# A hybrid decoder layer on 8 cores: part of the norm products on ScalarE and GpSimd, another placing and order of weight loads, and small moves in the order of work

**Trace summary.** How to read it: one execution, slowest core, us unless ns; L and a number is a source line. 1 busy time by engine, 2 the same in 40 slices (tenths; PEclk the granted TensorE clock), 3 DMA queues, 4 the chain that set the end, 5 groups by cost and what they waited for, 6 DMA issues and landing times.

```text
span 1474.0 us, 25277 instructions; the slowest of 8 cores (1463.1 to 1474.0 us)
## 1 busy us (share of the span) xinstructions
PE 1368.5 (93%) x7789; PEld 723.4 (49%) x7789; DVE 869.2 (59%) x1640; ACT 528.8 (36%) x1236; POOL 344.8 (23%) x485
## 2 busy tenths in 40 slices
PE   3899999989779999999899998999999999999994
PEld 1344444334346666665445433454444555665663
DVE  1444454547458767776855647766677655454654
ACT  3201002468333233334567633342433432203024
POOL 1000010001224344443210313444444100100002
PEclk9899999999889999999999999999999999999998
DMA  8853543456857856564456753756563442644513
GB/s 182 222 84 64 81 72 62 86 131 153 183 131 204 217 110 128 124 120 94 90 145 151 182 115 82 148 132 128 130 133 76 73 74 47 105 82 77 121 40 129
DMA packets 107937, 173.60 MB, mean 118 GB/s; under 512 B 26376, under 2 KB 63264, under 8 KB 107808
## 3 DMA queue, kind: packets, MB, share of 16 engines
q0 software_dynamic: 26784, 86.16, 35.8%
q1 hardware_dynamic: 81024, 85.84, 18.8%
HBM read 219.95 MB, written 38.16 MB: 175 GB/s over the span
## 4 chain that ended last, share of the span: by engine, by line
PE 77%; DVE 8%; ACT 4%; issue 4%; DMA 4%; POOL 2%; SPq 0%; DVEq 0%; POOLq 0%; ACTq 0%
PE pd L839 73%; PE pr L839 3%; DVE b_xn L1350 2%; DMA b_x<-xT 2%; DVE b_buf L1350 2%; ACT b_buf L1092 1%; DMA zg_t<-b_buf 1%; ACT L1092 1%; POOL b_buf L1605 1%; ACT b_dec L1092 1%; DVE b_x L1350 1%; POOL b_bca L1605 1%; DMA b_ring<-wst 1%; DVE b_xdt L1347 1%; DVE b_mtok L1350 0%
## 5 line engine op out<-in xcount | busy, mean ns | idle before, releaser
L839 PE MATMUL pd<-b_xn,b_ring 128*128 128x384 bf16 (+2 forms) x4040 | 786.8, 353 | 37.0 <-DVE b_xn L1350 18.5
L839 PEld LDWEIGHTS pd<-b_xn,b_ring 128*128 128x128 bf16 (+1 forms) x4040 | 396.1, 99 | 398.9 <-issue 74.2
L839 PE MATMUL pd<-b_gT,b_ring 128*128 128x384 bf16 (+2 forms) x1800 | 339.3, 346 | 6.2 <-DVE b_x L1350 5.7
L1092 ACT ACTIVATE b_buf<-pd 128x384 f32<-128x384 f32 (+1 forms) x274 | 147.3, 540 | 527.3 <-PE pd L839 493.8
L1350 DVE SCALAR_TENSOR_TENSOR b_buf<-b_buf,pd 128x384 f32<-128x384 f32 (+1 forms) x220 | 133.5, 607 | 289.3 <-ACT b_buf L1092 288.9
L1615 POOL DMA_DIRECT2D b_ring<-wst x186 | 103.9, 559 | 764.8 <-PE pd L839 723.8
L839 PEld LDWEIGHTS pd<-b_gT,b_ring 128*128 128x128 bf16 x1800 | 173.8, 99 | 154.7 <-issue 13.2
L1350 DVE SCALAR_TENSOR_TENSOR b_x<-pd,b_x 128x384 f32<-128x384 f32 (+2 forms) x328 | 191.4, 597 | 85.3 <-PE pd L839 83.9
L1347 DVE TENSOR_TENSOR b_gT<-b_buf,pd 128x384 bf16<-128x384 f32 (+1 forms) x220 | 133.7, 608 | 50.5 <-PE pd L839 37.2
L1350 DVE SCALAR_TENSOR_TENSOR b_xn<-b_x,b_pv,b_rstd 128x384 bf16<-128x384 f32 (+1 forms) x120 | 83.5, 740 | 31.9 <-ACT b_rstd L1092 31.8
L839 PE MATMUL pd<-b_ring,b_xn 128*128 128x512 bf16 x408 | 97.5, 389 | 3.5 <-ACT b_buf L1092 3.5
(11 more groups left out here) (145 smaller groups left out, 1024.6 us busy)
## 6 DMA issues: line engine op xcount, KB each, us to landing
b_ring<-wst POOLq DMA_DIRECT2D x120, 512.0 KB, 6.9
b_ring<-wst POOLq DMA_DIRECT2D x32, 384.0 KB, 5.6
b_ring<-wst POOLq DMA_DIRECT2D x32, 320.0 KB, 4.7
zg_t<-b_buf SPq DMA_DIRECT2D x34, 256.0 KB, 4.1
b_bca<-acum_t SPq DMA_DIRECT2D x17, 512.0 KB, 6.1
b_qkb<-qkb_t SPq DMA_DIRECT2D x17, 384.0 KB, 5.6
b_x<-xT SPq DMA_DIRECT2D x3, 1536.0 KB, 17.5
b_xc<-xc_t SPq DMA_DIRECT2D x17, 256.0 KB, 4.4
```

What stands on the lines that cost most here:

```text
L839: return e.matmul(out, lhsT=lhsT, rhs=rhs, start=start, stop=stop)
L1092: return e.activation(out=out, in_=in_, func=func, **kw)
```

**Starting point.**

- median of 3 runs: 1476.69 us (lowest 1476.36)
- profiled execution: 1475.69 us; span of the slowest core 1474.0 us
- spans of the 8 cores: 1463.1 to 1474.0 us
- PE busy: 1368.5 us (93%), granted clock 0.975
- DVE, ACT, POOL busy: 869.2 (59%), 528.8 (36%), 344.8 us (23%)
- chain that ended last: PE 77%, DVE 8%, ACT 4%, issue 4%, DMA 4%, POOL 2%
- PE busy in 0 to 55 us: 28.3 us; the first product with a loaded weight starts at 21.96 us
- PE busy in 1440 to 1474 us: 13.7 us
- first four weight loads issued: 11.12 us

**Task.**

```python
def _rms(x, w):
    xf = x.astype(jnp.float32)
    out = xf * lax.rsqrt(jnp.mean(xf * xf, axis=-1, keepdims=True) + EPS) * w.astype(jnp.float32)
    return out.astype(x.dtype)

def _swiglu(x, w_up, w_down):
    gate, up = jnp.split(x @ w_up, 2, axis=-1)
    return (jax.nn.silu(gate) * up) @ w_down

# a layer; _mixer holds two recurrences in parallel (SSD and gated linear attention),
# between the products h @ w_in and mixed @ w_out
x = x + 0.5 * _swiglu(_rms(x, g_ffn1), w_ffn1_in, w_ffn1_out)
mix, new_state = _mixer(_rms(x, g_mix), ssd0, conv0, gla0, w_in, ...)
x = x + mix
x = x + 0.5 * _swiglu(_rms(x, g_ffn2), w_ffn2_in, w_ffn2_out)
y = _rms(x, g_final)          # after the layer
```

**Patch.**

- The first weight load waits for nothing (before: the sixth block of x); the second waits for the eighth block of x. The second tile's x (`x1`) is asked for only after the second weights have landed.
- Of the eight N2 products of a norm's tile, two or three (blocks 2, 5, 7) are made in two steps: ScalarE writes x * g into a buffer, between its squares; GpSimd multiplies that by rstd. Some tiles of half 1 keep all, or all but one, on VectorE. In the output norm, blocks 1, 3, 5, 7 of two tiles of half 1 and blocks 1, 4 of the last go this way. Before, GpSimd multiplied all eight blocks of one tile and three of the last by rstd, and ScalarE then multiplied by g.
- A weight load takes the ring place whose reader ends first, not the next in turn.
- In half 1 the first four FA weights, not three, go over all of a tile before the next tile. The sums of one norm move behind a few units of the projection. The `mix` step of a chunk of half 1 comes one slot later.

```diff
-OB_GATES, OB_XBC, OB_END, OB_LAST = (0, 1, 2, 3, 6, 7), (0, 1, 2, 3, 4, 5), (0, 1, 2, 3), tuple(range(8))
+OB_GATES, OB_XBC, OB_END, OB_LAST = (0, 1, 2, 3, 6, 7), (0, 1, 2, 3, 4, 5), (0, 1, 2, 3), (0, 1, 2, 3, 5, 7)
...
+def pooled(j, h, ti):
+    if (j, h) == (0, 0) or (j, h, ti) in ((2, 0, 1), (2, 1, 2)):
+        return (2, 5, 7), (0, 1, 2, 3)
+    if (j, h, ti) in ((1, 0, 1), (1, 1, 2)):
+        return (2, 5), (4, 5)
+    if (j, h) == (0, 1):
+        return ((5,), (3,)) if ti == 2 else ((), ())
+    return (2, 5, 7), (4, 5, 6, 7)
+
+
+def pooled_end(h, ti):
+    if h == 1 and ti in (1, 3):
+        return (1, 3, 5, 7), (4, 5, 6, 7)
+    if ti == 4:
+        return (1, 4), (4, 6)
+    return (), ()
...
-HEAD = [4, 3]
+HEAD = [4, 4]
...
-            part += [("DT", h), q[0], ("GA", h, ti), ("DU", h)] + nxt[:1] + [q[1]] + nxt[1:2]
+            part += [("DT", h), q[0], ("GA", h, ti), ("DU", h)] + nxt[:1] + [q[1]]
...
         if k == 1:
-            out.append(("DE", h))
+            out += nxt[1:2] + [("DE", h)]
...
-            [("mty", p), ("o4b", p)] + ld("v"), [("mtg", p)] + ld("g"), [("mix", p)]]
+            [("mty", p), ("o4b", p)] + ld("v"), [("mtg", p)] + ld("g")] + ([[]] if p in CHUNKS[1] else []) + [[("mix", p)]]
...
+def places(slot_rel):
+
+
+    place, prev, turns = [], [], []
+    holds = [None] * NR
+    for s in range(len(slot_rel)):
+        b = min(range(NR), key=lambda k: (holds[k] is not None, 0 if holds[k] is None else slot_rel[holds[k]], k))
+        place.append(b)
+        prev.append(holds[b])
+        turns.append(1 + (turns[holds[b]] if holds[b] is not None else 0))
+        holds[b] = s
+    return place, prev, turns
+
+
-def spread(order, slots, first_use, last_use):
+def spread(order, prev, first_use, last_use):
 
 
     freed = {}
-    for s in range(len(slots) - NR):
-        freed.setdefault(last_use[s], []).append(s + NR)
+    for s in range(NR, len(prev)):
+        freed.setdefault(last_use[prev[s]], []).append(s)
...
-                def squares(i, h, ti, dst):
+                def squares(i, h, ti, dst, gcol):
                     t0, n, gsl, xsl = xtile(h, ti)
                     for kc in range(8):
                         at.wait_ge("xk%d" % kc if (h, ti) == (0, 0) else xsem[(h, min(ti, NTILE[h] - 1))], 16)
                         at.wait_ge("dv", i["xr"][kc])
                         act(dst(kc), xT[:, kc, gsl], AF.Square).then_inc(sem["ac"], 1)
+                        if kc in i["pooled"]:
+                            b, until, _ = i["pooled"][kc]
+                            if until:
+                                at.wait_ge(*until)
+                            at.wait_ge("pvg", 16)
+                            act(buf[b][:, 0:n], xT[:, kc, gsl], AF.Copy, scale=pv[:, gcol + kc:gcol + kc + 1]).then_inc(sem["ac"], 1)
...
-                def Y2(i, h, ti, kc):
-                    n = xtile(h, ti)[1]
-                    if i["pool"]:
-                        o = buf[i["ob"][0][0]][:, 0:n]
-                        at.wait_ge("pl", i["pl"] + 1)
-                        act(o, o, AF.Copy, scale=pv[:, PV_GF + kc:PV_GF + kc + 1]).then_inc(sem["ac"], 1)
...
                 def WL(s):
                     src, cols = P.slots[s]
                     if s >= NR:
-                        at.wait_ge("pe", P.slot_rel[s - NR])
-                    elif s == 0:
-                        at.wait_ge("xk5", 16)
+                        at.wait_ge("pe", P.slot_rel[P.prev[s]])
+                    elif s == 1:
+                        at.wait_ge("xk7", 16)
                     elif s == 4:
                         at.wait_ge("x1", 16)
-                    e.dma_start(out=slotv(s)[:, 0:cols], in_=wst_d[src, :, 0:cols]).then_inc(sem["w%d" % (s % NR)], 16)
+                    e.dma_start(out=slotv(s)[:, 0:cols], in_=wst_d[src, :, 0:cols]).then_inc(sem["w%d" % P.place[s]], 16)
+
+                def N2(i, j, h, ti, kc):
+                    t0, n, gsl, xsl = xtile(h, ti)
+                    if i["pool"]:
+                        at.wait_ge("ac", max(i["pool"][2], i["rs"]))
+                        at.wait_ge("pe", max(i["sq"], i["xfree"]))
+                        tt(X[:, kc, xsl], buf[i["pool"][0]][:, 0:n], rstd[:, 0:n], ALU.mult).then_inc(sem["gx"], 1)
 
                 def Y2(i, h, ti, kc):
-                    t0, n, gsl, xsl = xtile(h, ti)
+                    n = xtile(h, ti)[1]
                     if i["pool"]:
-                        b, until = i["ob"][0]
-                        if until:
-                            at.wait_ge(*until)
-                        at.wait_ge("ac", i["rs"])
-                        at.wait_ge("dv", i["x"])
-                        tt(buf[b][:, 0:n], xT[:, kc, gsl], rstd[:, 0:n], ALU.mult).then_inc(sem["pl"], 1)
+                        o = buf[i["pool"][0]][:, 0:n]
+                        at.wait_ge("ac", max(i["pool"][2], i["rs"]))
+                        tt(o, o, rstd[:, 0:n], ALU.mult).then_inc(sem["gx"], 1)
...
+                    if (h, ti) == (0, 1):
+                        at.wait_ge("w1", 16)
                     if (h, ti) != (0, 0):
                         c = xtile(h, ti)[2]
                         e.dma_start(out=xT[:, :, c], in_=xv[:, :, c]).then_inc(sem[n], 16)
```

More of the change, by code:

```diff
@@ L430, in __init__ @@
         self.dt_ready, self.dec_ready = {}, {}
-        c = dict(pe=0, ac=0, dv=0, pl=0)
-        turn = dict(ob=0, th=0, sc=0, pa=0)
+        c = dict(pe=0, ac=0, dv=0, pl=0, gx=0)
+        turn = dict(ob=0, th=0, sc=0, pa=0, gb=0)
         self.row_rel, self.room = {}, {}
@@ L441, in __init__ @@
         gread = 0
-        rread = ("dv", 0)
+        rread = {}
         y1pe = 0
@@ L483, in __init__ @@
                 i["xfree"] = max(xread[b] for b in cols_of(h, ti))
-                c["ac"] += 8
+                i["sq"], i["pooled"] = [], {}
+                kcs, bufs = pooled(*u[1:]) if k == "NS" else pooled_end(*u[1:])
+                for kc in range(8):
+                    c["ac"] += 1
+                    i["sq"].append(c["ac"])
+                    if kc in kcs:
+                        take(i, "gb" if k == "NS" else "ob", bufs, ("gx", c["gx"] + 1 + kcs.index(kc)))
+                        c["ac"] += 1
+                        i["pooled"][kc] = i["gb" if k == "NS" else "ob"][-1] + (c["ac"],)
             elif k in ("N1", "Y1"):
-                i["rstd"] = rread
-                i["sq"] = self.at[("NS" if k == "N1" else "YS",) + u[1:]]["ac"]
+                i["rstd"], rread = rread, {}
+                i["sq"] = self.at[("NS" if k == "N1" else "YS",) + u[1:]]["sq"]
                 self.bank_rel.append(("ac", c["ac"] + 1))
@@ L497, in __init__ @@
                 i["xfree"] = max(xread[b] for b in cols_of(h, ti))
-                c["dv"] += 1
-                rread = ("dv", c["dv"])
-                self.xn.setdefault((j, h, ti), []).append(c["dv"])
+                i["pool"] = self.at[("NS", j, h, ti)]["pooled"].get(kc)
+                by = "gx" if i["pool"] else "dv"
+                c[by] += 1
+                rread[by] = c[by]
+                self.xn.setdefault((j, h, ti), []).append((by, c[by]))
             elif k == "Y2":
@@ L504, in __init__ @@
                 i["x"] = self.xready[(h, ti, kc)]
-                take(i, "ob", OB_END if ti < NTILE[h] else OB_LAST, None)
-                i["pool"] = (h, ti) == (1, 1) or (ti == 4 and kc in (1, 4, 7))
+                i["pool"] = self.at[("YS", h, ti)]["pooled"].get(kc)
+                by = "gx" if i["pool"] else "dv"
                 if i["pool"]:
-                    c["pl"] += 1
-                    c["ac"] += 1
-                else:
-                    c["dv"] += 1
-                rread = ("pl", c["pl"]) if i["pool"] else ("dv", c["dv"])
+                    i["ob"] = [i["pool"][:2]]
+                else:
+                    take(i, "ob", OB_END if ti < NTILE[h] + 1 else OB_LAST, None)
+                c[by] += 1
+                rread[by] = c[by]
             elif k == "FA":
@@ L648, in __init__ @@
                 first_use.setdefault(s, u)
-        self.order = spread(self.order, self.slots, first_use, last_use)
+        self.place, self.prev, self.turns = places(self.slot_rel)
+        self.order = spread(self.order, self.prev, first_use, last_use)
         self.total = c
@@ L794, in build @@
         R2b, R3b = Rk[2][:].bitcast(BF16), Rk[3][:].bitcast(BF16)
-        names = ("consts pvg pvec wgk conv init onesb aexp pe ac dv pl stq stx stv stz stg "
+        names = ("consts pvg pvec wgk conv init onesb aexp pe ac dv pl gx stq stx stv stz stg "
                  "ldxc ldqkb ldz ldg lda ldv R gtm decT xsm xsb scT xdt xdtw t2 dST yi yx stm t1 ST STb tz "
@@ L819, in slotv @@
         def slotv(s):
-            return ring[:, (s % NR) * 2048:(s % NR + 1) * 2048]
+            return ring[:, P.place[s] * 2048:(P.place[s] + 1) * 2048]
         xsem = {(0, 0): "x0", (0, 1): "x1", (1, 0): "x2", (1, 1): "x3", (1, 2): "x4"}
@@ L846, in weights @@
                 def weights(s):
```

(54 more changed lines are left out.)

**Outcome.** New time over old: 1.0067, so slower.

The changed kernel takes 1487.25 us (median of four, 1485.62 to 1488.07), where the kernel before takes 1476.69 us measured beside it (median of three, 1476.36 to 1477.28): 1.0067 times as long, 95% interval 1.005 to 1.0085. It is slower by about 10 us, clear of the noise, where 17 us less was forecast. Now and then an execution of any of these kernels falls into a slower state, in which the cores of one die show a lower granted clock and the time is up to 229 us longer; every time given here is of the other executions.

A forecast was written before the change was run, and what follows sets the result against it. TensorE was taken as the bound, busy for 1368.5 of 1474.0 us. Weights 5 + norm products 6 + `mix` 4 + end 4 - sharing 2 = 17 us won, so 1459 us, range 1447 to 1474 us.

The forecast's parts named there:

- The start: Up to TensorE's resumption after the second x tile's squares: early first weight load wins 0 us, at worst 3 us lost.
- the same bytes must land before TensorE can go on: At the start: the same bytes must still land first, x1 now last, so 0 us counted, at worst 3 lost.
- the right chain: At the start: TensorE's banks wait until ScalarE has squared the second x tile, which takes 4.26 us once it lands.
- The stuck GpSimd stream: Norm tiles: GpSimd holds norm products in the stream that also issues weight loads; part of the way to about 1485 us.
- The later `mix`: Recurrence: the later `mix` takes about 4 us of TensorE's 6.9 us wait for `b_mtok`.
- The end: Output norm: of TensorE's 7.17 us wait about 4 us go, with four GpSimd products instead of eight, none followed by ScalarE.
- Norms and weights: Other weight waits, 7.1 us, shrink by about 5 us; of the 18.5 us for norm products about 6 us go.
- sharing: Norm products: VectorE slows beside GpSimd, one product 3.51 us against about 0.74 alone; may eat 2 us.
- all that can be won is idle time of TensorE: Whole kernel: about 105 us of TensorE idle time, and only the part made up of the touched waits, can be won.
- The split of the waits: TensorE's touched waits by totals: 18.5 us for norm products, 14.8 us for weights, 6.9 us for the recurrence's `b_mtok`.
- The forecast's own way to the other side: GpSimd's stream, ScalarE's copies and slower VectorE lose 1 to 2 us per norm tile, x1 3 us later: about 1485 us.

**Why the prediction was wrong.**

The forecast was 1459 us, 17 us less than before; the changed kernel took 1487.25 us, 1.0067 times as long. **The main cause is the start: the second x tile is requested only after the second weights have landed, so it comes later, and everything that hangs on it too.** ScalarE starts on it at 36.9 us in the median of the cores, 28.5 in the kernel before. The landmark here is the second reciprocal root of a norm, which ScalarE takes once this tile is squared and summed: with that one wait taken out, it starts at 41.2 us instead of 52.1 (40.6 in the kernel before), and the median span of the cores falls from 1478.3 to 1469.4 us. The second cause is the empty slot ahead of the `mix` step: with it taken out alone, the recurrence of half 1 takes 282.0 us instead of 289.7, and the kernel 1.0018 times the time of the one before.

- **The start was counted as 0 us, at worst 3 lost; it lost 11.5 us.** The step was that the same bytes must land before TensorE can go on, so the order of the requests hardly matters. It failed twice over. The same bytes needn't land first: with the wait taken out, the tile landed at 27.5 us, ahead of the third and fourth weights (30.4 and 32.9 us), for which nothing waited. And a request that waits for another's completion leaves the DMA engines idle: 0.48 busy from 11 to 17 us against 1.04 before and 0.99 without the wait. In the changed kernel the tile was asked for at 22.8 us, with two weight loads still under way, and took 14 us. Of the 11.5 us, 8.4 are the later tile; 3.1 came after it, 2.1 of them in ScalarE's three copies (0.71 us each, about 0.5 in the forecast). The forecast had the right chain (ScalarE squares the second tile, then frees TensorE's banks), but left out when that tile is asked for, which the diff says.
- **The stuck GpSimd stream was named as a risk and was there, but cost little.** TensorE's longest wait, 17.8 us, ends with a GpSimd product that stood behind a weight load waiting for the second tile. With the two loads moved behind the products the wait went and the second root came only 0.5 us earlier: TensorE then waited 12.1 us for ScalarE, which waited for the same tile. Two engines waited for one transfer, in parallel. About 1.7 us more would have come (an estimate from the next sums, which took 3.57 us there with the clock at its lower level, and 1.89 in the changed kernel). In the Trainium skill, "Perfetto Trace Analysis", section "Tensor Engine Instruction (MATMUL, LD_WEIGHTS)", ACT, DVE and GPSIMD are called strict FIFO; the trace agrees: GpSimd stood 19.2 us at that load, and its three products, which had all they needed from 19.8 us on, ran right behind it, at 38.35 us.
- **The later `mix` was to win 4 us; it lost 7.5.** The wait for `b_mtok` (6.9 us) did go, as forecast. But with one more slot a chunk's mix falls on the third slot of the next chunk, and TensorE's products there wait 0.9 us, eight times, for ScalarE's copy of the mix (7.4 us together); waits for `b_t`, `b_attT` and `b_xdtw` grew besides (9.7 us together, where the old slot has 0.9 for the last and lists none for the other two). The forecast took a wait as time to be had, and did not look at what would meet the moved step.
- **The end was to win 4 us; it won nothing.** The wait of 7.17 us behind GpSimd did go. In its place ScalarE, which now scales blocks between its squares, must have a free buffer first; the four buffers it shares over the tiles are freed by stores, and it waited 10.4 us for these. TensorE's last sums waited 4.23 us behind it. With the 192-token tile between the others left to VectorE, the stretch from the 19th root to the end took 23.7 us instead of 28.9; before the change it took 28.6, so with that one tile left to VectorE the forecast 4 us were there (TensorE's idle time in this stretch: 18.4 us before, 14.3 so).
- **Norms and weights were to win 11 us, less 2 for sharing; about 10.6 us came, but that it fits is luck.** TensorE's waits for weights, 14.8 us, are gone, and the three stretches of norms and projections got 5.7, 3.8 and 1.1 us shorter. Yet TensorE's idle time there, which is what the forecast counted, fell by 3.6, 0.9 and 1.0 us only, 5.5 together. The rest is its busy time, 131.9 to 129.1 and 442.2 to 437.7 us with the same products, in the first of the two at a granted clock of 0.959 instead of 0.933 (median of the cores). The forecast began with the step that all that can be won is idle time of TensorE; over the whole span that idle time grew by 15.6 us, and 7.7 us of busy time went because the clock was at its lower level for 55 us and not 73. So the change lost more than its time shows. Why the clock was granted more stays open. The split of the waits was wrong too: the one for VectorE's norm products, to shrink by 6 us, stayed at 18.7 us (18.5 before). The parts of this gain were not taken apart, but for the free choice of ring places: without it a weight wait of 8.5 us is back and the median span is 3.8 us longer, of which 2.8 us are the granted clock in the recurrence.
- The forecast's own way to the other side came to about 1485 us, near what was measured, and that is luck as well. It lost 1 to 2 us on each norm tile, which the stretches with norms don't show, and had x1 3 us late, where it was 8.4; it had neither the `mix` step nor the buffers.
- With the three losses undone together the kernel took 1464.72 us, 0.989 times the kernel before (0.9849 to 0.9931). So the forecast erred in three terms, each of a part of the change that adds an order: a request after a landing, a step after a slot, a square after a store.

**What to carry to other kernels.**

Before you count a moved load as free, write down when it is requested and what is in flight until then: making one transfer wait for another's landing idled the DMA engines here and put bytes that nothing waited for ahead of those that all waited for. When two engines wait for one event, the wait that the profile lists as longest may be worth nothing; take it away and see what stands behind it. A step moved by one slot to mend a wait must be checked against what shares that slot. When a stretch got shorter, look whether TensorE's idle time or its busy time shrank: with the same products, less busy time was the granted clock here, and no wait that had been mended.

**What the runs showed of the hardware.**

Splitting a norm's products between VectorE and GpSimd saved next to nothing, and made the first tile slower. In the kernel before VectorE made that tile's eight in 5.39 us. With the weight loads moved out of the way, five on VectorE and three on GpSimd, started together, took 6.43 us (the first pair of lines); apart, as the changed kernel ran them, they took 3.40 and 3.74 us, together 7.14 (the second pair).

```profile
20.22 6.43 DVE L1395 SCALAR_TENSOR_TENSOR b_xn<-b_x,b_pv,b_rstd 128x512 bf16<-128x512 f32 x5 [18.82 <-ACT b_rstd L1137]
20.33 5.11 POOL L1652 TENSOR_TENSOR b_xn<-b_buf,b_rstd 128x512 bf16<-128x512 f32 x3 [1.92 <-ACT b_rstd L1137]
```

```profile
19.87 3.40 DVE L1393 SCALAR_TENSOR_TENSOR b_xn<-b_x,b_pv,b_rstd 128x512 bf16<-128x512 f32 x5 [18.47 <-ACT b_rstd L1135]
38.35 3.74 POOL L1650 TENSOR_TENSOR b_xn<-b_buf,b_rstd 128x512 bf16<-128x512 f32 x3
```

Over the whole kernel (groups of the page: busy us, mean ns of one, then idle us before them), in the changed kernel:

```profile
L1393 DVE SCALAR_TENSOR_TENSOR b_xn<-b_x,b_pv,b_rstd 128x384 bf16<-128x384 f32 (+1 forms) x85 | 74.8, 911 | 35.4 <-ACT b_rstd L1135 35.3
...
L1650 POOL TENSOR_TENSOR b_xn<-b_buf,b_rstd 128x384 bf16<-128x384 f32 (+1 forms) x35 | 44.6, 1293 | 63.3 <-ACT b_rstd L1135 53.3
```

VectorE gave up 35 of 120 products and its time on them fell from 83.5 only to 74.8 us, as the mean of one rose from about 700 to 880 ns (busy time by count). Of its products 128x512 in the changed kernel, the 19 during which GpSimd ran no product of its own took 743 ns each (mean) and the 12 others 1694 ns; the longest took 3.43 us, while GpSimd made two:

```profile
862.20 3.43 DVE L1393 SCALAR_TENSOR_TENSOR b_xn<-b_x,b_pv,b_rstd 128x512 bf16<-128x512 f32 x1
862.56 2.51 POOL L1650 TENSOR_TENSOR b_xn<-b_buf,b_rstd 128x512 bf16<-128x512 f32 x2
```

The Trainium skill, "SBUF — State Buffer", section "Who interferes with whom", says that a VectorE instruction with two SBUF inputs contends with a GpSimd instruction that reads SBUF, and that the shared pair of ports is "an exclusive lock". These products have two SBUF inputs, and the trace agrees for the most part: 743 ns and GpSimd's 2.51 us in a row make 3.25 of the 3.43 us, and 6.43 us for the first tile is near the 7.14 of the two parts in a row.

TensorE's granted clock moved these times as much as a mended wait did: with the same order of work the recurrence of half 1 took 289.6 us at a granted clock of 0.988 and 294.1 us at 0.971, and the changed kernel's busy time of TensorE was 7.7 us below that of the kernel before at 0.981 against 0.975.
